# One more outstanding transfer for the x row tiles of the first stage

**Profiler page.** The page is one execution under the profiler, slowest core; times in us unless marked ns, Lnnn a source line. Parts: engine busy times, 40 slices in busy tenths (PEclk is TensorE's granted clock), DMA queues, the critical chain, the costliest instruction groups (busy, mean ns, idle before and its releaser), DMA issues.

```text
span 684.9 us, 11666 instructions; the slowest of 8 cores (683.1 to 684.9 us)
## 1 busy us (share of the span) xinstructions
PE 663.4 (97%) x3617; PEld 333.2 (49%) x3678; DVE 381.9 (56%) x846; ACT 290.0 (42%) x614; POOL 174.7 (26%) x263
## 2 busy tenths in 40 slices
PE   5899999999999999999999999999999999999995
PEld 2655444475455454554444444444444444444442
DVE  3674687532654636333457676684555555555556
ACT  4672343242322223222577777733433233323445
POOL 2000265130313213010365576640101010101000
PEclk9999999999999999999999999999999999999998
DMA  8891258960095831319092040055343445344503
GB/s 199 225 276 30 34 76 126 149 96 4 3 152 79 136 63 14 64 24 146 3 144 40 7 73 1 1 123 139 77 125 98 124 109 131 93 115 117 138 16 124
DMA packets 57102, 63.29 MB, mean 92 GB/s; under 512 B 33617, under 2 KB 39889, under 8 KB 57042
## 3 DMA queue, kind: packets, MB, share of 16 engines
q0 software_dynamic: 17632, 27.56, 27.3%
q1 hardware_dynamic: 39120, 34.39, 18.3%
q10 hardware_dynamic: 290, 0.59, 0.3%
HBM read 74.10 MB, written 8.39 MB: 120 GB/s over the span
## 4 chain that ended last, share of the span: by engine, by line
PE 92%; DMA 3%; DVE 2%; issue 1%; ACT 1%; DVEq 0%; SPq 0%; ACTq 0%
PE ps L388 35%; PE ps L517 16%; PE ps L418 10%; PE ps L540 8%; PE ps L489 8%; PE ps L561 7%; DMA sb_mixT<-x 3%; PE ps L454 2%; PE ps L503 1%; PE ps L476 1%; PE ps L468 1%; PE ps L369 1%; PE ps L405 1%; DVE sb_regB L998 1%; DVE sb_regA L1028 0%
## 5 line engine op out<-in xcount | busy, mean ns | idle before, releaser
L388 PE MATMUL ps<-sb_regA,sb_regB 128*128 128x512 bf16 x1126 | 259.3, 378 | 2.1 <-ACT sb_regB L759 0.3
L388 PEld LDWEIGHTS ps<-sb_regA,sb_regB 128*128 128x128 bf16 x1160 | 110.2, 97 | 123.8 <-issue 0.2
L517 PE MATMUL ps<-sb_wout,sb_mixT 128*128 128x512 bf16 x500 | 112.5, 379 | 0.6
L759 ACT ACTIVATE sb_regB<-ps 128x512 bf16<-128x512 f32 (+1 forms) x85 | 48.5, 572 | 106.3 <-PE ps L418 49.4
L517 PEld LDWEIGHTS ps<-sb_wout,sb_mixT 128*128 128x128 bf16 x512 | 50.0, 98 | 59.9
L759 ACT ACTIVATE sb_mixT<-ps 128x512 bf16<-128x512 f32 x64 | 38.2, 597 | 85.4 <-PE ps L388 85.4
L1376 POOL TENSOR_TENSOR sb_mixT<-sb_mixT,sb_regB 128x512 bf16<-128x512 bf16 x32 | 37.0, 1156 | 140.7 <-DVE sb_regB L1081 136.1
L418 PE MATMUL ps<-sb_regA,sb_regB 128*128 128x410 bf16 x400 | 70.2, 336 | 0.0
L1074 DVE SCALAR_TENSOR_TENSOR sb_regB<-sb_regB,sb_convw 128x512 bf16<-128x512 bf16 x56 | 59.1, 1056 | 6.2 <-DVE sb_regB L1070 0.5
L540 PE MATMUL ps<-sb_regB,sb_regA 128*128 128x512 bf16 x252 | 57.7, 379 | 0.2
L561 PE MATMUL ps<-sb_regB 128*128 128x512 bf16 x243 | 55.9, 379 | 1.2 <-DVE sb_regA L1168 0.9
(11 more groups left out here) (136 smaller groups left out, 710.7 us busy)
## 6 DMA issues: line engine op xcount, KB each, us to landing
sb_regB<-w_in POOLq DMA_DIRECT2D x48, 256.0 KB, 7.0
sb_mixT<-x SPq DMA_DIRECT2D x16, 512.0 KB, 7.2
sb_regA<-x SPq DMA_DIRECT2D x16, 512.0 KB, 4.1
out<-sb_regA SPq DMA_DIRECT2D x14, 512.0 KB, 2.6
sb_wout<-w_kv POOLq DMA_DIRECT2D x4, 1024.0 KB, 13.3
sb_wout<-w_out POOLq DMA_DIRECT2D x4, 1024.0 KB, 11.9
sb_wout<-w_qt POOLq DMA_DIRECT2D x1, 2048.0 KB, 19.5
sb_wout<-w_xo POOLq DMA_DIRECT2D x1, 2048.0 KB, 19.8
```

What stands on the lines that cost most here:

```text
L388: ins = e.matmul(out=ps[:, :], lhsT=wblk[:, slot, k, :], rhs=hT[:, k, 2 + tg * 512:2 + (tg + 1) * 512], start=(k == 0), stop=(k == 7))
L517: ins = e.matmul(out=psf[S1B[cg]][:, :], lhsT=mixT[:, jc, t * 128:(t + 1) * 128], rhs=wout[:, jc, cg * 512:(cg + 1) * 512], start=(n == 0) ...
L759: e.activation(out=out, in_=psf[n % 3][:, 0:width], func=func).then_inc(s_of[g[0]], 1)
```

**Starting point.**

- span of the profiled execution (slowest core): 684.9 us (683.1 to 684.9 over the cores)
- measured, median of 3 runs: 686.84 us
- TensorE matmul busy: 663.4 us, 97%
- VectorE, ScalarE, GpSimd busy: 381.9, 290.0, 174.7 us
- TensorE's share of the chain that ended last: 92%
- load of `x` into `mixT` in that chain: 3%
- mean granted TensorE clock, all cores: 0.997 to 0.998
- `x` tile, 512 KB, issue to landing: 4.6 / 7.2 / 10.3 us (least, median, most)
- the queue's issues of `x4` to `x15`: from 10.53 to 41.15 us
- TensorE idle between 17 and 50 us, by the timeline: 0.23, 0.80, 0.31, 0.58, 0.50, 0.32, 0.27, 0.20 us: 3.21 us
- TensorE from 50.98 us on, to 90 us: no wait of 0.2 us or more

**Task.**

```python
h = rms_norm(x, norm_mix_g)                      # (B, S, 1024)
gb, gc, xa, za, u, v, zb = split(h @ w_in, 7)    # 1024 columns each
a = gb * causal_depthwise_conv(gc * xa, conv_w) * silu(za)
b = chunked_spatial_gating(gelu(u), gelu(v), ...) * silu(zb)
x = x + concat([a, b]) @ w_out
h, m = rms_norm(x, norm_x_g), rms_norm(mem, norm_mem_g)
x = x + memory_cross_attention(h, m, w_q, w_kv, w_xo)
out = rms_norm(x, norm_final_g)
```

**Change tried.** The tile load waits for an earlier tile than before: `x4` to `x7` wait for the tile three places back instead of two, and `x8` to `x15` for the one four places back instead of three. So up to three, and then up to four, tile loads are under way at once. The buffers, the order of the loads and the waits on free buffers (`x13` to `x15`) stay, and so do the weight loads.

```diff
                 if i >= 4:
-                    e.wait_ge(s_x[i - 2 if i < 8 else i - 3], 16)
+                    e.wait_ge(s_x[i - 3 if i < 8 else i - 4], 16)
                 if i >= NXS:
                     e.wait_ge(s_hn, NPOS[i - NXS])
                 e.dma_start(out=xst(i), in_=x_d[i * 128:(i + 1) * 128, :]).then_inc(s_x[i], 16)
```

**Effect.** The kernel needs nearly the same time, 0.25% more.

The changed kernel takes 688.04 us against 686.48 us for the kernel before (medians of 18 runs each). The ratio is 1.0025, with a 95% interval of 1.0014 to 1.0035: about 1.6 us slower, where 1.1 us faster was forecast.

The account below looks back on a forecast made before the run. The prediction took TensorE to bound the kernel, busy 663.4 of 684.9 us. From 686.84 us it took 1.1 us of saved waits, with nothing lost, giving about 685.7 us, range 683.8 to 688.0 us.

Parts of the forecast that it names:

- What can be won lies before 50 us, in TensorE's waits: TensorE between 17 and 50 us: the change can win only its eight waits there, together 3.21 us.
- Tiles behind `x6` come earlier, since the DMA engines have room from 20 to 30 us: DMA share 0.76 from 20 to 30 us, room for about 2.4 us of transfers: tiles some 1 to 2 us earlier.
- That is worth 1.1 us of 1.70: TensorE's waits of 0.80, 0.58 and 0.32 us, put down to late tiles: about two thirds counted as won.
- Nothing lost: Cost of the earlier transfers, counted as nothing; tiles of the full DMA stretches were said only to share the bandwidth.
- The way to the other side: `x4` takes bandwidth from `x2`, `x3` and weight blocks at TensorE's start; 1.5 us later, nothing regained: 688.3 us. No own chance.
- The clock is at its upper level throughout and gives nothing: Clock over the whole kernel: already at its upper level, so no gain from it.

**Why the prediction was wrong.**

The main cause is that `x4`, the fifth tile of `x`, sent out at the landing of `x1` instead of `x2`, goes ahead of the second weight block of the projections, which the landing of `x1` also releases, with `x5` to `x7` behind it. From 12 to 14 us, where the weight blocks had 77 to 99% of the DMA engines' time on the eight cores, they have 34 to 50%. The second block then takes 9.5 to 10.1 us to land instead of 6.2 to 7.5, and TensorE, which has its tiles by then, waits 0.6 to 1.7 us for it on all eight cores. With `x4` to `x7` alone moved the kernel took 688.12 us, a ratio of 1.0020; with everything of the change but `x4` it was 686.49 us, a ratio of 0.9999. With the whole change kept and the second to fourth weight blocks released one landing earlier, the ratio to the kernel before was 0.9994. The average core lost about 1.0 us (684.2 to 685.2); the measured time, which is that of the slowest core, lost 1.6.

`x4` by itself doesn't make all of the loss. Moved alone it gave a ratio of 1.0007, with an interval from 0.9994 to 1.0020, and lengthened the average core by 0.3 us (684.2 to 684.5, seven executions), where `x4` to `x7` together lengthened it by 1.3 us (684.2 to 685.5). `x5` to `x7` alone gave 0.9999. The second block is about as late with `x4` alone (9.1 to 10.6 us), but the fourth lands after 9.7 to 11.9 us, against 11.9 to 13.9 with `x4` to `x7`.

Point by point:

- **What can be won lies before 50 us, in TensorE's waits: right.** On every core of both kernels the time from the end of the halo matmuls (48 short ones, which end between 50 and 56 us) to the end of the program was 632.4 to 633.3 us; the whole difference was made ahead of it.
- **Tiles behind `x6` come earlier, since the DMA engines have room from 20 to 30 us: right, though the room was read too large.** The share there was 0.76 on the slowest core, from which it was read, but 0.84 to 0.92 on the seven others; after the change it was 0.97 to 1.04 on all eight. The last of the sixteen tile loads went out at 34 to 36 us on the eight cores instead of 38 to 41.
- **That is worth 1.1 us of 1.70: wrong, on two counts.** The 1.70 us were read from one core, the slowest of one execution. The 0.58 us among them is VectorE's: it is 0.58 us on seven of the eight cores before the change and on all eight after. Waits like the other two (0.80 and 0.32 us, for ScalarE's copies) stood on four of the eight cores only, and the other four had none. Those four were the four slowest of that execution, so this alone doesn't rule out a gain in the slowest core; the measurement does. With all changed but `x4`, no core waited for a ScalarE copy or for a weight block, and the ratio was still 0.9999 (0.9988 to 1.0010): no gain that can be measured in the slowest core, and 0.2 us in the average of the eight (684.2 to 684.0).
- **"Nothing lost": this is the step that failed.** The sum of the forecast put the cost of earlier transfers at nothing. It had seen that the stretch from 10 to 20 us is full, and that tiles there "only share the bandwidth", but not counted those they share it with: the weight blocks that TensorE needs at about 18 and 25 us. In the six microseconds from the issue of the second block their queue moved 0.37 MB instead of 0.51 on core 4, and in place of nothing TensorE waits 0.6 to 1.7 us for that block on every core.
- **The way to the other side was named and given too little weight.** It had `x4` take bandwidth from `x2`, `x3` and the weight blocks, and 688.3 us as its price; 688.04 was measured. Of the three it was the weight blocks: `x2` and `x3` landed at 9.7 to 10.8 and 11.2 to 12.4 us, about as before (9.5 to 11.0 and 11.3 to 12.5). That the price came so close is partly luck. It supposed blocks 1.5 us late and nothing regained; the second block landed some 3 us late, at 18.3 to 19.4 us instead of 15.2 to 16.2, and TensorE waited 0.6 to 1.7 us of that.
- **"The clock is at its upper level throughout and gives nothing": wrong on the slowest core.** After the wait of 3.04 us its clock stood at the lower level, and the next eight matmuls of 512 columns took 3.20 us instead of 1.89. Core 4 lies 3.7 us above the median of its die, 688.6 against 684.9; the wait and the slower matmuls, 3.04 and 1.31 us, are enough for that.

**What to carry to other kernels.**

A deeper line of prefetches on one queue isn't free while another queue still brings something needed sooner: list what else is under way in that stretch and when each is needed, and release the earliest needed first. A wait read on the slowest core of one execution is worth a forecast only if the other cores have it too; here a look at all eight would have shown that 0.58 of the 1.70 us stands behind VectorE on every core, and that half of the cores had none of the rest. Where a stage's DMA share is near 1, as here, an earlier transfer can be somebody else's later one: with `x4` first the second weight block landed 3 us later, and with the weight blocks first again `x4` landed some 2.5 us later than after the change.

**What the runs showed that was not expected.**

A wait of two to three microseconds can cost more than itself. These are the windows of core 4 after the change, around its wait for the fourth block (the last three numbers are the granted clock, the DMA share and GB/s).

```profile
26.00:27.80 1.80, 0.00 (x0) 0.01 (x1) 0.60 (x2) 0.47 (x3) 0.00 (x0) 0.81 1.01 320
27.80:29.00 1.20, 1.18 (x3) 0.42 (x4) 0.00 (x0) 0.00 (x0) 0.53 (x1) 0.50 0.91 244
29.00:31.00 2.00, 2.00 (x9) 0.82 (x8) 0.00 (x0) 0.00 (x0) 0.00 (x0) 0.62 0.91 234
31.00:33.00 2.00, 2.00 (x38) 1.93 (x36) 1.70 (x3) 1.43 (x2) 0.06 (x1) 1.00 1.08 236
```

TensorE is idle, the clock falls to 0.50, that is 1.2 GHz, and it is back at 1.00 from 31 us on; the lower level added 3.20 - 1.89 = 1.31 us to the eight matmuls. With `x4` to `x7` alone moved, the clock also fell on core 4 after a wait of 2.35 us and on core 5 after 2.12 us, but stood at 1.00 on core 2 around one of 2.23 us. With `x4` alone moved it fell on core 6, the slowest, after a wait of 2.31 us. The Trainium skill, "TensorE: Matmul & The Clock Gate", part 1, says that an idle array drops to half its clock; the trace agrees, with 0.50.

The second surprise is that one 512 KB transfer, whose issue on core 4 came 2.7 us earlier (8.19 us instead of 10.91), lengthened a 256 KB transfer on another queue by as much, from 7.3 to 10.0 us. With that one transfer alone moved it took 9.1 to 10.6 us on the eight cores, against 6.2 to 7.5.

The third is that a full DMA share says little about the bytes. From 12 to 14 us on core 4 the engines were busy all the time both before and after (the two queues' shares add up to 1.04 and 1.00), but they moved 171 GB/s with the weight blocks nearly alone and 269 GB/s with the tiles among them.
